# Expert weights in 2 MB transfers of 16 KB pieces, and a token gather of 8 passes instead of 9

## The edit

Slots are 2 MB, and the ring has 8. A gate and up slot holds two rows of the weight matrix on each partition (rows 2p and 2p + 1 of 256), a down slot four, so that each partition gets one contiguous piece of 16 KB; before, it was 8 KB for both. To match this the normalised tokens are written with even and odd columns apart, the router's weights are loaded in that order, and TensorE takes row group k of slot c with column group 4k + c of the tokens. The hidden values are transposed with a stride of 4 instead of 2. The slots are counted as used, and waited for, one by one as before, each now twice as large.

The third token tile has 64 tokens. Its second bf16 part now lies on partitions 64 to 127 of the first part's tile, whose one-hot columns there repeat those of the lower half, so that one pass takes both: 8 passes instead of 9. For this the router's products, the masks, the ranks and the gates of that tile are formed on all 128 partitions (its two small products are made twice, once for each half), ScalarE makes one more copy, and GpSimd's memsets of the table and of two parts are left out.

```diff
 CHUNK = 2048
-RING = 16
-GU_CHUNKS, DN_CHUNKS = DK, FK // 2
+WIDE = 2 * CHUNK
+RING = 8
+GU_CHUNKS, DN_CHUNKS = DK // 2, FK // 4
...
+        PARTS = [(q, i) for i in range(2) for q in range(3)] + [(0, 2), (2, 2)]
...
         def expert_chunk(eng, turn_, r, c):
             e, k = turn_ * TURN + r, slot(r, c)
-            dst = big[:, k * CHUNK:(k + 1) * CHUNK]
+            dst = big[:, k * WIDE:(k + 1) * WIDE]
             if c < GU_CHUNKS:
-                src = a["w_gate_up"][0, bass.ds(e, 1), c * P:(c + 1) * P, :].rearrange("a p n -> p (a n)")
+                row = 2 * c * P
+                src = a["w_gate_up"][0, bass.ds(e, 1), row:row + 2 * P, :].rearrange("a (p k) n -> p (a k n)", k=2)
             else:
-                row = 2 * (c - GU_CHUNKS) * P
-                src = a["w_down"][0, bass.ds(e, 1), row:row + 2 * P, :].rearrange("a (p k) n -> p (a k n)", k=2)
+                row = 4 * (c - GU_CHUNKS) * P
+                src = a["w_down"][0, bass.ds(e, 1), row:row + 4 * P, :].rearrange("a (p k) n -> p (a k n)", k=4)
             eng.dma_start(dst, src).then_inc(S(f"w_landed{k}"), 16)
...
                 for k in range(DK):
-                    mm = pe.matmul(psum[0:n, i, 0:NE], xnT[:, k, t0:t0 + n], wrt[:, k, :],
-                                   start=(k == 0), stop=(k == DK - 1))
+                    for at in range(0, P, n):
+                        mm = pe.matmul(psum[at:at + n, i, 0:NE], xnT[:, k, t0:t0 + n], wrt[:, 2 * (k % 4) + k // 4, :],
+                                       start=(k == 0), stop=(k == DK - 1), skip_group_check=True)
...
                 for k in range(DK):
-                    for i in range(3):
-                        for q in range(3):
-                            mm = pe.matmul(psum[:, XB, k * SLOT:(k + 1) * SLOT], parts[:, q, i, k * P:(k + 1) * P], pb[:, i, :],
-                                           start=(i == 0 and q == 0), stop=(i == 2 and q == 2))
+                    for n, (q, i) in enumerate(PARTS):
+                        mm = pe.matmul(psum[:, XB, k * SLOT:(k + 1) * SLOT], parts[:, q, i, k * P:(k + 1) * P], pb[:, i, :],
+                                       start=(n == 0), stop=(n == len(PARTS) - 1))
...
                     for c in range(GU_CHUNKS):
                         pe.wait_ge(S(f"w_landed{slot(r, c)}"), 16 * loads(turn_, r, c))
-                        for gu in range(2):
-                            for hf in range(2):
-                                base = slot(r, c) * CHUNK + gu * FF + hf * 512
-                                mm = pe.matmul(psum[SLOT * hf:SLOT * hf + SLOT, GB + gu, :], xeT[:, c, :], big[:, base:base + 512],
-                                               start=(c == 0), stop=(c == GU_CHUNKS - 1), skip_group_check=True)
-                        mm.then_inc(S("chunks_used"), 1)
-                        if c in (1, 3, 5):
-                            combine(g, c // 2)
...
+                        for k in range(2):
                             for gu in range(2):
                                 for hf in range(2):
+                                    base = slot(r, c) * WIDE + k * CHUNK + gu * FF + hf * 512
+                                    mm = pe.matmul(psum[SLOT * hf:SLOT * hf + SLOT, GB + gu, :], xeT[:, GU_CHUNKS * k + c, :], big[:, base:base + 512],
+                                                   start=(c + k == 0), stop=(c == GU_CHUNKS - 1 and k == 1), skip_group_check=True)
...
+                        mm.then_inc(S("chunks_used"), 1)
+                        if c < 3:
+                            combine(g, c)
...
                 nc.scalar.copy(parts[0:n, 1, i, :], rest[0:n, i, :]).then_inc(S("mid_ready"), 1)
+                if n < P:
+                    nc.scalar.copy(parts[n:P, 0, i, :], rest[0:n, i, :]).then_inc(S("mid_ready"), 1)
...
-            for q in range(3):
-                do(nc.gpsimd.memset(parts[64:128, q, 2, :], 0.0))
-            pool.sem_inc(S("zeros_set"), 1)
-            do(nc.gpsimd.memset(tab[:, :, :], 0.0))
+            do(nc.gpsimd.memset(parts[64:128, 2, 2, :], 0.0))
             pool.sem_inc(S("zeros_set"), 1)
...
-                v.scalar_tensor_tensor(out=xm[i][0:n, :], in0=acc[0:n, i, :], scalar=inv, in1=nmb[0:n, :],
+                v.scalar_tensor_tensor(out=cut(xm[i][0:n, :], 2, D // 2), in0=halves(acc[0:n, i, :]), scalar=inv, in1=halves(nmb[0:n, :]),
                                        op0=ALU.mult, op1=ALU.mult).then_inc(S("xm_ready"), 1)
```

More of the change, by code:

```diff
@@ L115, in __call__ @@
                 self.wait()
-        FIRST = CHUNKS * CHUNK
+        FIRST = CHUNKS * WIDE
         big = sb("big", [P, FIRST + 3 * DK * T + 4 * T])
@@ L232, in hybrid_stream_step @@
         gm, um, sg, hm = w.take(512), w.take(512), w.take(512), w.take(512)
-        hm = cut(hm, 2, P, 2)
+        hm = cut(hm, P, 4)
         osb = w.take(512)
@@ L424, in _ @@
                     sp.wait_ge(S("pj_done"), T_ML)
-                    sp.dma_start(wrt, a["w_router"][0].rearrange("(k p) e -> p k e", p=P)).then_inc(S("wrt_landed"), 16)
+                    sp.dma_start(wrt.rearrange("p (c k) e -> p c k e", k=2), a["w_router"][0].rearrange("(c p k) e -> p c k e", p=P, k=2)).then_inc(S("wrt_landed"), 16)
                 if g >= 24:
                     sp.wait_ge(S("states_stored"), 160)
-                    for c in ((0, 1, 2), (3, 4, 6), (7, 8, 9), (10, 11))[g - 24]:
+                    for c in ((0,), (1, 3), (4,), (5,))[g - 24]:
                         expert_chunk(sp, 0, 0, c)
             sp.wait_ge(S("bias_placed"), 24 * 16)
-            expert_chunk(sp, 0, 0, BGS)
+            expert_chunk(sp, 0, 0, BGS // 2)
             sp.wait_ge(S("xm_ready"), 3)
@@ L781, in _ @@
                     before = cst[0:nb, C_TRI:C_TRI + n] if b == i else ones[0:nb, 0:n]
-                    pe.matmul(psum[0:n, 4, i * NE:(i + 1) * NE], before, msk[0:nb, b, :], start=(b == 0), stop=(b == i))
+                    for at in range(0, P, n):
+                        pe.matmul(psum[at:at + n, 4, i * NE:(i + 1) * NE], before, msk[0:nb, b, :],
+                                  start=(b == 0), stop=(b == i), skip_group_check=True)
             for b in range(3):
@@ L812, in _ @@
             pe.wait_ge(S("parts_ready"), 3)
+            pe.wait_ge(S("mid_ready"), 4)
+            pe.wait_ge(S("zeros_set"), 1)
             pe.wait_ge(S("bias_placed"), 24 * 16)
@@ L824, in expert @@
                         pe.wait_ge(S(f"w_landed{slot(r, c)}"), 16 * loads(turn_, r, c))
-                        for gu in range(2):
-                            for hf in range(2):
-                                base = slot(r, c) * CHUNK + gu * FF + hf * 512
-                                mm = pe.matmul(psum[SLOT * hf:SLOT * hf + SLOT, GB + gu, :], xeT[:, c, :], big[:, base:base + 512],
-                                               start=(c == 0), stop=(c == GU_CHUNKS - 1), skip_group_check=True)
-                        mm.then_inc(S("chunks_used"), 1)
-                        if c in (1, 3, 5):
-                            combine(g, c // 2)
-                        if c == 6:
-                            pe.wait_ge(S("csel_ready"), g + 1)
+                        for k in range(2):
                             for gu in range(2):
                                 for hf in range(2):
-                                    base = gu * FF + hf * 512
-                                    pe.matmul(psum[SLOT * hf:SLOT * hf + SLOT, GB + gu, :], csel, bgu3[0:3 * NE, base:base + 512],
-                                              start=False, stop=False, skip_group_check=True)
+                                    base = slot(r, c) * WIDE + k * CHUNK + gu * FF + hf * 512
+                                    mm = pe.matmul(psum[SLOT * hf:SLOT * hf + SLOT, GB + gu, :], xeT[:, GU_CHUNKS * k + c, :], big[:, base:base + 512],
+                                                   start=(c + k == 0), stop=(c == GU_CHUNKS - 1 and k == 1), skip_group_check=True)
+                            if c == GU_CHUNKS - 1 and k == 0:
+                                pe.wait_ge(S("csel_ready"), g + 1)
+                                for gu in range(2):
+                                    for hf in range(2):
+                                        base = gu * FF + hf * 512
+                                        pe.matmul(psum[SLOT * hf:SLOT * hf + SLOT, GB + gu, :], csel, bgu3[0:3 * NE, base:base + 512],
+                                                  start=False, stop=False, skip_group_check=True)
+                        mm.then_inc(S("chunks_used"), 1)
+                        if c < 3:
+                            combine(g, c)
                     pe.wait_ge(S("pw_ready"), g + 1)
@@ L847, in expert @@
                     for m in range(4):
-                        mm = turn(psum[:, (HB, UB)[m // 2], m % 2 * P:(m % 2 + 1) * P], hm[:, m // 2, :, m % 2], P)
+                        mm = turn(psum[:, (HB, UB)[m // 2], m % 2 * P:(m % 2 + 1) * P], hm[:, :, m], P)
```

(31 more changed lines are left out.)

## The computation

```python
logits = jnp.dot(x, w_router) + b_router              # (320, 32)
top_val, top_idx = lax.top_k(logits, TOP_K)           # TOP_K = 4
gates = jax.nn.softmax(top_val, axis=-1)
...
def expert_block(args):                               # xb: tokens of expert e
    xb, e = args
    gu = jnp.dot(xb, w_gate_up[e]) + b_gate_up[e]     # (1024) x (1024, 2048)
    g = jnp.minimum(gu[:, :D_FF], SWIGLU_LIMIT)
    up = jnp.clip(gu[:, D_FF:], -SWIGLU_LIMIT, SWIGLU_LIMIT)
    hdn = (up + 1.0) * (g * jax.nn.sigmoid(SWIGLU_ALPHA * g))
    return jnp.dot(hdn, w_down[e]) + b_down[e]        # (1024) x (1024, 1024)
```

## Where the time went without the edit

| | before |
|---|---|
| time, median of 3 (lowest to highest) | 1308.88 us (1308.01 to 1310.18) |
| the profiled execution's own time | 1307.82 us |
| span of its profile | 1306.1 us |
| TensorE matmul busy | 1247.9 us (96%) |
| VectorE, ScalarE, GpSimd busy | 467.4, 168.2, 255.1 us |
| chain that ended last, largest shares | PE L828 27%, PE L866 14%, PE L491 13%, SyncE's queue L367 9%, DMA of w_gate_up 4% |
| w_gate_up: issues, size, median issue to landing | 256, 1024 KB, 22.8 us |
| w_down: issues, size, median issue to landing | 128, 1024 KB, 24.5 us |
| TensorE's mean granted clock | 0.986 of full speed |

### Its profile

How to read it: one execution, slowest core, us unless ns; L and a number is a source line. 1 busy time by engine, 2 the same in 40 slices (tenths; PEclk the granted TensorE clock), 3 DMA queues, 4 the chain that set the end, 5 groups by cost and what they waited for, 6 DMA issues and landing times.

```text
span 1306.1 us, 22600 instructions
## 1 busy us (share of the span) xinstructions
PE 1247.9 (96%) x7932; PEld 566.5 (43%) x7933; DVE 467.4 (36%) x931; ACT 168.2 (13%) x299; POOL 255.1 (20%) x444
## 2 busy tenths in 40 slices
PE   7999999999599999999999999999999999999995
PEld 4666666667443333343333334333333343333332
DVE  5758757231732222232222223222222232222224
ACT  3651015102300000000000000000000000000002
POOL 1067760000421111112111111111111112111100
PEclk9999999999699999999999999999999999999998
DMA  8323331497379999999999999999999999999994
GB/s 223 97 65 97 97 97 65 132 319 302 146 295 417 421 421 423 422 422 422 422 422 422 422 422 422 422 422 422 422 422 422 422 422 423 422 422 422 423 422 182
DMA packets 97120, 440.89 MB, mean 338 GB/s; under 512 B 16100, under 2 KB 45312, under 8 KB 47936
## 3 DMA queue, kind: packets, MB, share of 16 engines
q1 hardware_dynamic: 94720, 439.31, 83.5%
q10 hardware_dynamic: 2368, 1.15, 0.3%
HBM read 437.97 MB, written 1.87 MB: 337 GB/s over the span
## 4 chain that ended last, share of the span: by engine, by line
PE 71%; SPq 10%; DVE 9%; DMA 4%; ACT 3%; issue 2%; POOL 0%; DVEq 0%; POOLq 0%; ACTq 0%
PE psum L828 27%; PE psum L866 14%; PE psum L491 13%; SPq L367 9%; PE psum L808 6%; DMA big<-in_w_gate_up_dram 4%; PE psum L747 3%; PE psum L469 2%; DVE m L1647 1%; DVE m L1650 1%; DVE m L1644 1%; PE psum L503 1%; ACT m L1114 1%; PE psum L590 1%; PE psum L838 1%
## 5 line engine op out<-in xcount | busy, mean ns | idle before, releaser
L828 PE MATMUL psum<-big,m 128*64 128x512 f32 x2048 | 474.0, 597 | 2.2 <-DVE m L1627 1.1
L1634 DVE TENSOR_TENSOR acc<-acc,psum 128x512 f32<-128x512 f32 (+1 forms) x198 | 126.9, 681 | 584.1 <-PE psum L808 584.1
L828 PEld LDWEIGHTS psum<-big,m 128*64 128x64 f32 x2048 | 137.4, 136 | 304.5 <-issue 277.0
L866 PE MATMUL psum<-big,m 128*64 128x512 f32 x1024 | 226.8, 595 | 0.0
L491 PE MATMUL psum<-big,m 128*128 128x320 f32 x576 | 167.3, 446 | 2.5 <-PE psum L491 0.9
L1232 POOL COPY m<-uT 96x64 bf16 x32 | 7.5, 234 | 675.7 <-PE psum L852 675.4
L491 PEld LDWEIGHTS psum<-big,m 128*128 128x128 f32 x576 | 109.6, 195 | 54.1 <-issue 13.6
L866 PEld LDWEIGHTS psum<-big,m 128*64 128x64 f32 x1024 | 71.3, 137 | 134.2 <-issue 129.5
L808 PE MATMUL psum<-m 64*128 64x512 f32 (+1 forms) x396 | 110.0, 632 | 3.9 <-DVE acc L1634 2.9
L1114 ACT ACTIVATE m<-m 128x512 f32<-128x512 f32 x32 | 20.2, 630 | 581.6 <-DVE m L1644 581.6
L794 PE MATMUL psum<-m 128*128 128x64 bf16 x2376 | 76.8, 195 | 5.6 <-POOLq L1228 5.6
(11 more groups left out here) (257 smaller groups left out, 818.1 us busy)
## 6 DMA issues: line engine op xcount, KB each, us to landing
big<-in_w_gate_up_dram SPq DMA_DIRECT2D x256, 1024.0 KB, 22.8
big<-in_w_down_dram SPq DMA_DIRECT2D x128, 1024.0 KB, 24.5
m<-in_w_in_dram SPq DMA_DIRECT2D x18, 1024.0 KB, 5.4
m<-in_w_s_glu_dram SPq DMA_DIRECT2D x8, 512.0 KB, 4.0
m<-in_w_out_dram SPq DMA_DIRECT2D x4, 1024.0 KB, 11.0
acc<-in_x_prompt_dram SPq DMA_DIRECT2D x4, 512.0 KB, 5.3
m<-in_w_ml_out_dram SPq DMA_DIRECT2D x2, 1024.0 KB, 5.0
out_dram<-acc SPq DMA_DIRECT2D x2, 512.0 KB, 2.6
```

Of the source, the lines that this page charges most:

```text
L828: mm = pe.matmul(psum[SLOT * hf:SLOT * hf + SLOT, GB + gu, :], xeT[:, c, :], big[:, base:base + 512], start=(c == 0), stop=(c == GU_CHUNKS ...
L866: mm = pe.matmul(psum[SLOT * hf:SLOT * hf + SLOT, DB, :], hT[:, m, half, :], big[:, base:base + 512], start=False, stop=(c == DN_CHUNKS - ...
L1634: v.tensor_tensor(x, x, psum[0:n, CB + hf, :], ALU.add).then_inc(S("added"), 1)
```

## A guess before measuring

TensorE and DMA bound the expert stage almost equally: TensorE 1308.9 - 4.0 - 7.8 - 0.4 = 1296.7 us; DMA 1308.9 + 3.6 - 0.5 = 1312 us, or 1298 to 1302 with 1 to 1.5% more rate. Forecast 1300 us, range 1294 to 1312.

## Timing with the edit

The edit hardly moved the run time (-0.12%).

The changed kernel takes 1306.55 us (median, 1304.9 to 1308.91) where the kernel before, timed beside it, takes 1307.95 us (1305.86 to 1310.18). The ratio is 0.9988 with a 95% interval of 0.9983 to 0.9994: faster by 0.12%, and not the 9 us (1308.9 to 1300), 0.7%, that was forecast. Yet both parts of the change did what they were made for: the gather is shorter and the weights come faster.

What follows compares the result with a forecast made beforehand.

Steps and rivals of the forecast that it cites:

- The gather's saving in each block: TensorE's expert blocks: 72 gather passes at 2.27 us become 64 at 2.02, saving 7.8 us over 31 blocks.
- no wait worth the name: TensorE in the expert stage: it repeats one block in 28.82 us practically without waiting.
- The first gather: TensorE ahead of the weights: the first gather gives some 0.4 us.
- The rate: DMA weight stream: half a fixed cost per piece or transfer gone, 1 to 1.5% over 422 GB/s; each per cent 9.2 us.
- What the DMA side alone would give: DMA weight stream: 1312 us at an unchanged rate, 1298 to 1302 us with 1 to 1.5% more rate.
- The late weights: Last block's down product: began at 1282.6 instead of 1278.6 us, a late weight transfer costing 4.0 us.
- The coarser slots: DMA side: 2 MB slots come free 1.8 us later and leave 1.8 us more product at the end, 3.6 us.
- the case that the prediction priced at 1312 us: DMA weight stream: 8 KB pieces already run at full rate, nothing won, coarser slots show in full; 1312 us.
- the two sides: Expert stage: TensorE's side, 1296.7 us alone, and the DMA side, 1312 us at unchanged rate; 1.6% more rate levels them.

## Looking back

### Why the prediction was wrong

**What decided the outcome.** The kernel became 1.4 us faster because the weights no longer came late at the end, and nothing in the change shortened TensorE's round. In the profile before, the last four blocks took 29.35, 29.80, 29.81 and 29.83 us instead of 28.84 on average, 3.4 us in all; after, every one takes 28.91. VectorE's last product (L1650) in the profile before, at the start and the end of these four:

```profile
1161.98 0.69 DVE L1650 SCALAR_TENSOR_TENSOR m<-m 128x512 f32<-128x512 f32 x1
...
1280.77 0.69 DVE L1650 SCALAR_TENSOR_TENSOR m<-m 128x512 f32<-128x512 f32 x1
```

Against that, each block became 0.07 us longer on average, 2.2 us over 31 blocks. The first down product to the last took 897.4 us before (385.21 to 1282.60) and 896.3 after (384.43 to 1280.75). The stretch ahead of them was 0.8 us shorter in the profiled executions; 0.4 us of this is the first gather, and the rest says nothing, as the first block's last VectorE product starts anywhere from 381.56 to 384.65 us in the eight profiles of this case. Late weights, longer blocks and first gather give 3.4 - 2.2 + 0.4 = 1.6 us, near the measured 1.4.

**The gather's saving in each block, 7.8 us over 31 blocks: this step failed.** The prediction saw "no wait worth the name" in TensorE's round, took TensorE, busy 99% of the time, for the engine whose own work sets the block, and counted every microsecond taken off it. But after the gather TensorE waits for VectorE and ScalarE to form the hidden values. The gather before took 2.27 us and still left a wait of 0.23 us; after, it took 2.04 us and left 0.46 us. In the kernel before with one gather pass of the nine taken out and nothing else, blocks stayed at 28.82 us, and the time was 1308.42 us against 1308.98 (ratio 0.9998, 0.9988 to 1.0008). In the changed kernel with a ninth pass put back, blocks stayed at 28.91 us and the time was 1306.96 us. With VectorE's product of gate and sigmoid left out, one link of that chain, blocks fell to 28.30 us, and only there did a ninth pass show, with 28.49. The row to read was a small one, in the waits of the kernel before from 400 to 1280 us: the transposes (L469) waiting for VectorE's last product (L1650), with us in all, times, longest:

```profile
PE psum L469 <- DVE m L1650: 6.8, 30, 0.2
```

Thirty waits, one in each block of that stretch, of a quarter of a microsecond: little time, but it says which work ends last there. After the change the same wait (L472 for L1658) has 14.4 us in 31 waits.

**The first gather, 0.4 us: right.** It stands ahead of the loop, with nothing of VectorE or ScalarE to hide it, and went from 4.00 to 3.56 us.

**The rate, 1 to 1.5% more from halving a fixed cost for each piece or transfer: right.** Which of the two carries the cost was left open; it is the piece, the contiguous run of bytes for one partition. The rate went from 422 to 428 GB/s, and with 2 MB transfers cut into 8 KB pieces it was 422 again. Blocks that wait for weights tell it more finely: 29.82 us for an expert's weights in 8 KB pieces, 29.37 us in 16 KB pieces. Each of the 16 DMA engines moves 96 pieces of 8 KB or 48 of 16 KB for one expert, so, if the cost is the same for pieces of both sizes, 0.45 us / 48 gives an estimate of 9.4 ns for each piece.
**What the DMA side alone would give, about 1298 us at 1.5% more rate: close.** With VectorE's product of gate and sigmoid left out, so that the weights and not TensorE's round set the end, the kernel took 1299.1 us with eight gather passes and 1300.1 with nine. The forecast of 1300 us would have needed such a shorter round.

**The late weights, which the prediction took to cost 4.0 us at the end: right in kind, 3.4 us by the block times.** The 4.0 came from a pace of 28.82 us for every block, while every fourth took 28.90. The weight stream ended 12 us earlier, at about 1272 us instead of 1284, but only these 3.4 us of it lay on the path. At 428 GB/s an expert's weights still take 29.37 us against TensorE's 28.91, so the lead of the ring still shrinks by about 0.46 us in each block; it is now merely large enough for 32 experts.

**The coarser slots, charged with 3.6 us because a slot of 2 MB comes free later and leaves more product after the last transfer: right, but only where the weights bind.** With 2 MB slots and 8 KB pieces, the case that the prediction priced at 1312 us, the kernel took 1311.1 us (ratio 1.0022, 1.001 to 1.0033). In the changed kernel TensorE never waits for weights in the loop, and this cost does not appear.

**A cost that the prediction did not see, 2.2 us.** The change put TensorE's wait for the hidden values behind its wait for the weights, ahead of the first down product. With the two waits put back in the old order, blocks fell from 28.91 to 28.82 us, with every fourth at 28.90, and the kernel took 1304.12 us (ratio 0.9958, 0.9944 to 0.9972), 4.9 us less than before instead of 1.4.

The forecast was for a kernel faster by 9 us in the likeliest case. The measured 1306.55 us lies inside its range of 1294 to 1312, but that range also held the time of the kernel before, 1308.9, so this says nothing for the reasoning. Of the two sides, the one that it had right (the DMA rate) could give no more than the late weights, since TensorE's round was the other limit; and the saving that should have shortened that round was in the shadow of VectorE.

### What to carry to other kernels

A busy share of 99% does not say that an engine's own work sets the pace: look in each round for the short wait that occurs every time, and at what releases it, before counting any saving on the engine that waits. Where two limits lie within a few per cent, a ring hides the slower one until its lead is used up; compare the time per round of both sides, count how long the lead lasts, and price a gain on either side only up to the other. Test a saving by the time of a round in the middle as well as by the kernel's time, which the other side may set at the end. When a change reorders code, keep the order of its waits, or measure it by itself: here two waits in the other order cost 2.2 us, where the change as a whole won 1.4 us.

### What the runs showed of the hardware

- A stream of weight transfers that never runs dry moved 422 GB/s in pieces of 8 KB, whether the transfers were of 1 or 2 MB, and 428 or 429 GB/s in pieces of 16 KB. An expert's weights took 29.82 and 29.37 us, which an equal cost of 9.4 ns per piece on each engine would explain (an estimate from these two times). With that taken off as well, 12.58 million bytes would take 29.37 - 48 x 0.0094 = 28.92 us, 435 GB/s, an estimate again. The page "DMA: Bandwidth & Descriptors", section "Where 436 GB/s comes from", of the Trainium skill has a ceiling of 435.2 GB/s for the 16 ports into SBUF; no run here reached it, and the estimate agrees with it.
- On TensorE the order of two waits ahead of one product mattered, though one of the two events had come long before (in the changed kernel weights issued at 693.5 us had landed 17.8 us later and were used at 731.4 us): a weight load began 0.06 us after the late event with its wait first, and 0.11 us after with its wait second, and took 0.20 against 0.23 us; a block took 28.82 against 28.91 us. Every fourth block, the third in each turn of the loop over four experts, was at 28.90 us in both kernels with the faster order; in the kernel before its first down weight load also began late, 0.37 us after the bias product ahead of it (442.44 to 442.81) where other blocks had 0.30 (471.34 to 471.64) and the changed kernel 0.36 (702.08 to 702.44). What sets that block apart and why the order matters, the runs do not show.
- The records of a gather of 72 small matmuls lasted 2.27 us, yet where nothing else held them up, the next matmuls began 2.11 us after the gather's start. With 64 the records lasted 2.04 us, and the next matmuls began after 1.89 us, 0.06 us after the VectorE product that they waited for. So a wait counted from the end of such records comes out too short, here by 0.15 us or more.
- The share of time in which the DMA engines were busy was 1.01 at both rates: it did not show that one ran 1.5% below the other.
